# Score passes of the second attention with 128 rows, and its programs joined to the region of its projection

### What is the reference?

```python
def mixer_fox_nsa(h, w_in, b_f, cmp_pe, cmp_w1, cmp_w2, w_out):
    ...
    proj = h @ w_in
    ...
    o_fox = fox_attention(fq.reshape(hd), fk.reshape(hd), fv.reshape(hd), log_f)
    ...
    return jnp.concatenate([o_fox, o_nsa], axis=-1) @ w_out

# fox, for each head:  softmax(q @ k.T / sqrt(64) + c[t] - c[s], causal) @ v
# nsa, for each head:  gate0 * softmax(q @ kc.T, 31 blocks) @ vc
#                    + gate1 * softmax(q @ ks.T, causal) @ vs
#                    + gate2 * softmax(q @ kw.T, causal) @ vw, all with a linear bias in distance
```

### What does the change do?

There are four edits. Each score tile's low pass takes all 128 rows of the query tile and stands right behind its high pass; for fox this needs the keys' low part in both halves of the rows, so the projection writes it twice, the odd heads' copy in a tile that overlays the first half of `mixed`. The attention's programs are put in the projection's block: the barrier between them goes, and explicit waits take its place, with the PSUM pairs of the projection shifted by two. The clearing of used semaphores moves to the last block. In the first mixer's input projection, the sum for the bonus (TensorE) and its use (VectorE) come one group of the projection later.

```diff
-            if s == 23:
+            if s == 24:
                 scan.bonus(dve, 0)
...
-            if s == 22:
+            if s == 23:
                 scan.bonus_sum(pe, 0)
...
+        self.fk_lo = self.fk_lo[0], nc.alloc_sbuf_tensor_at("fk_low_odd", [P, FOX_H // 2, T], F32R, offset=mixed_at)
...
-                [(halves[e], a.fk_hi[halves[e], 2 * i + e, :], a.fk_lo[halves[e], i, :]) for e in range(2)]
+                [(halves[e], a.fk_hi[halves[e], 2 * i + e, :], a.fk_lo[e][halves[half], i, :]) for e in range(2) for half in range(2)]
...
+                if s == first_of[5]:
+                    dve.wait_ge(mapped, 1)
...
+    n_low = sum(len(parts_of(s)[1]) for s in parted)
+    keys_ready = [(low, n_low), (kept_gates, 3), (kc_low, 1), (picked, 1), (steep_low, 1)]
+    return keys_ready, freed(n_panels - 2), freed(n_panels - 1), (cut, 3), (kept_gates, 3)
...
-        with nc.Block() as block:
-
-            @block.sync
-            def _(sp):
-                k.clear_given_back(sp)
...
-                        made = [(e, t, *parts(e, t)) for e, t in group]
-                        for e, t, out, q, hi, lo in made:
-                            if kind == "fox":
-                                h = 2 * i + e
-                                pe.matmul(out, a.pick[:, h:h + 1].broadcast_to([P, P]), a.steep[:, 0:(t + 1) * P], start=True, stop=False)
-                            pe.matmul(out, q, hi, start=kind != "fox", stop=False)
-                        for e, t, out, q, hi, lo in made:
-                            last = pe.matmul(out, q[rows_of(e)], lo, start=False, stop=True)
...
+                    if kind == "fox":
+                        h = 2 * i + e
+                        pe.matmul(out, a.pick[:, h:h + 1].broadcast_to([P, P]), a.steep[:, 0:n], start=True, stop=False)
+                    pe.matmul(out, q, hi, start=kind != "fox", stop=False)
+                    return pe.matmul(out, q, lo, start=False, stop=True)
...
+            for wait in keys_ready + [banks_free]:
+                pe.wait_ge(*wait)
+            scores(0)
+            scores(1)
+            for s in range(n_steps):
+                if s == 0:
+                    pe.wait_ge(*values_ready)
...
+            dve.wait_ge(*dist_ready)
+            dve.wait_ge(*gates_ready)
...
+            pool.wait_ge(*projected)
+            pool.wait_ge(*values_ready)
...
-                    attn_project(k, t, block, a, x, [(taken, KT)])
-        attention(k, a, mixed)
+                    t.take_pairs(2)
+                    parts = attn_project(k, t, block, a, x, [(taken, KT)])
+                    attention(k, a, mixed, block, (k.panel_used, k.first_panel["attn_out"]), parts)
```

More of the change, by code:

```diff
@@ L1518, in __init__ @@
         self.vs, self.vw = f.sb("vs", [P, TT, P]), f.sb("vw", [P, TT, P])
-        self.fk_lo = f.sb("fk_low", [P, FOX_H // 2, T], F32R)
+        self.fk_lo = f.sb("fk_low", [P, FOX_H // 2, T], F32R), None
         self.steep = f.sb("steep", [P, T], F32R)
@@ L1525, in __init__, with add_early @@
         self.pick = f.sb("pick", [P, FOX_H], F32R)
-    def add_early(self, nc, f):
+    def add_early(self, nc, f, mixed_at):
+        self.fk_lo = self.fk_lo[0], nc.alloc_sbuf_tensor_at("fk_low_odd", [P, FOX_H // 2, T], F32R, offset=mixed_at)
         self.b_f, self.nq_scale = f.sb("b_f", [FOX_H, 1]), f.sb("nq_scale", [P, NSA_H // 2])
@@ L2089, in _, with attention @@
                 dve.tensor_tensor(a.kc_lo[:], ps[:, 6:8, 0:32], a.kc_hi[:], ALU.subtract).then_inc(kc_low, 1)
-def attention(k, a, heads):
+    n_low = sum(len(parts_of(s)[1]) for s in parted)
+    keys_ready = [(low, n_low), (kept_gates, 3), (kc_low, 1), (picked, 1), (steep_low, 1)]
+    return keys_ready, freed(n_panels - 2), freed(n_panels - 1), (cut, 3), (kept_gates, 3)
+def attention(k, a, heads, block, projected, parts):
     nc, ps = k.nc, k.ps
+    keys_ready, banks_free, values_ready, dist_ready, gates_ready = parts
     steps = [("cmp", i) for i in range(NSA_H // 2)] + [("fox", i) for i in range(FOX_H // 2)]
@@ L2404, in attention_layer, with _, scores, tile @@
-def attention_layer(k, mixed):
+        @block.tensor
+        def _(pe):
+            def scores(s):
+                kind, i = steps[s]
+                if s:
+                    pe.wait_ge(lowered, 2 * TT * s)
+                g = i // 2
+                def tile(e, t):
+                    at = slice(t * P, (t + 1) * P)
+                    q = (a.fq if kind == "fox" else a.nq)[:, 2 * i + e, at]
+                    if kind == "cmp":
+                        out = ps[:, 3 * e, t * 32:(t + 1) * 32]
+                        pe.matmul(out, q, a.kc_hi[:, g, :], start=True, stop=False)
+                        return pe.matmul(out, q, a.kc_lo[:, g, :], start=False, stop=True)
+                    bank, c = s_at[e][t]
+                    n = (t + 1) * P
+                    hi, lo = {"fox": (a.fk_hi[:, 2 * i + e, 0:n], a.fk_lo[e][:, i, 0:n]), "slc": (a.ks_hi[:, g, 0:n], a.ks_lo[:, g, 0:n]),
+                              "win": (a.kw_hi[:, g, 0:n], a.kw_lo[:, g, 0:n])}[kind]
+                    out = ps[:, bank, c:c + n]
+                    if kind == "fox":
[3 more added lines that the diff above has]
+                    return pe.matmul(out, q, lo, start=False, stop=True)
+                for group in ([(0, 1)], [(1, 3), (0, 3)], [(1, 2), (0, 2)], [(1, 0), (0, 0)], [(1, 1)]):
+                    if group == [(1, 1)]:
+                        pe.wait_ge(crossed, s + 1)
+                    for e, t in group:
+                        last = tile(e, t)
+                    if group == [(0, 1)]:
+                        last.then_inc(crossed, 1)
+                last.then_inc(scored, 1)
+            def turn(n):
+                s, i, _, _ = pieces[n]
+                cmp = steps[s][0] == "cmp"
+                for u in sorted({2 * s + i} if cmp else {2 * s + part[0] for part in piece_parts[i]}):
+                    pe.wait_ge(scaled, u + 1)
+                    if not cmp:
+                        pe.wait_ge(scaled_a, scaled_apart(u))
+                        pe.wait_ge(scaled_v, scaled_apart(u))
+                if n >= 2:
+                    _, _, who, shows = pieces[n - 2]
+                    pe.wait_ge(out_of_bank[who], shows)
+                bank = turn_bank + n % 2
+                if cmp:
+                    u = (2 * s + i) % slots
+                    for t in range(TT):
+                        last = pe.transpose(ps[0:32, bank, t * P:(t + 1) * P], z[:, u, t * 32:(t + 1) * 32], k.ident[:])
+                else:
+                    for e, j, c in piece_parts[i]:
+                        for t in range(j, TT):
+                            at = z_at[t] + j * P
+                            last = pe.transpose(ps[:, bank, c + (t - j) * P:c + (t - j + 1) * P], z[:, (2 * s + e) % slots, at:at + P], k.ident[:])
+                last.then_inc(turned, 1)
+            def mix(s, j):
+                kind, i = steps[s]
+                if kind == "cmp" and j:
+                    return
+                if j == 0:
+                    for n in pieces_of(s)[-2:]:
+                        pe.wait_ge(out_of_bank[pieces[n][2]], pieces[n][3])
+                    if first_of_head(s) and heads_before[s]:
+                        pe.wait_ge(kept, heads_before[s])
+                first, final = first_of_head(s) and j == 0, last_of_head(s) and j in (0 if kind == "cmp" else TT - 1,)
+                for e in range(2):
+                    out = ps[rows_of(e), out_bank, :]
+                    if kind == "cmp":
+                        last = pe.matmul(out, a.vc[:, i // 2, :], w_T[0:32, e, 0:T], start=first, stop=final)
+                        continue
+                    v = {"fox": a.fv[:, j, (2 * i + e) * HD:(2 * i + e + 1) * HD] if kind == "fox" else None,
+                         "slc": a.vs[:, j, (i // 2) * HD:(i // 2 + 1) * HD], "win": a.vw[:, j, (i // 2) * HD:(i // 2 + 1) * HD]}[kind]
+                    last = pe.matmul(out[:, j * P:T], v, w_T[:, e, w_at[j]:w_at[j] + T - j * P], start=first, stop=final)
+                if j == TT - 1 or kind == "cmp":
+                    last.then_inc(mixed, 1)
+            for wait in keys_ready + [banks_free]:
[5 more added lines that the diff above has]
+                    pe.wait_ge(*values_ready)
+                for n in pieces_of(s):
+                    turn(n)
+                if s + 2 < n_steps:
+                    scores(s + 2)
+                for j in range(TT):
+                    mix(s, j)
@@ new lines, in _, with lower, weigh, add @@
+        @block.vector
+        def _(dve):
+            def lower(u):
+                s, e, at = u // 2, u % 2, u % slots
+                kind, h = steps[s][0], 2 * steps[s][1] + e
+                dve.wait_ge(scored, s + 1)
+                if s >= slots // 2:
+                    dve.wait_ge(turned, first_piece[s - slots // 2 + 1])
+                if kind == "cmp":
```

(125 more changed lines are left out.)

193 lines of the change are left out of this document (removed).

### Where does the old version spend its time?

One profiled execution on the slowest core, in us unless ns is written; L12 is line 12 of the kernel. 1 busy time (PEld: TensorE's weight loads), 2 busy tenths in 40 slices (PEclk: granted clock), 3 DMA queues, 4 the chain that ended last, 5 costly groups with the idle time before them and its releaser, 6 DMA issues. The chain is left out here.

```text
span 2012.2 us, 32823 instructions
## 1 busy us (share of the span) xinstructions
PE 1912.5 (95%) x13761; PEld 1543.2 (77%) x13761; DVE 912.0 (45%) x1344; ACT 747.7 (37%) x1259; POOL 222.5 (11%) x305
## 2 busy tenths in 40 slices
PE   7999888789999999999899899999999999999998
PEld 6776777657888888777755588888888888888887
DVE  5346666555433444465357555334322444343223
ACT  6533444243321332245357544222222553222222
POOL 3012665100000000000223200000130000000000
PEclk9999999999999999999789999999999899999999
DMA  5311000012323232532200022323233112322221
GB/s 180 102 63 64 4 4 3 11 42 84 105 84 105 84 105 84 108 93 87 76 1 1 1 84 84 100 89 96 76 114 96 60 43 85 104 84 95 84 89 69
DMA packets 152068, 147.97 MB, mean 74 GB/s; under 512 B 13532, under 2 KB 149882, under 8 KB 151930
## 3 DMA queue, kind: packets, MB, share of 16 engines
q1 hardware_dynamic: 151804, 145.91, 23.5%
q10 hardware_dynamic: 126, 0.04, 0.0%
HBM read 143.84 MB, written 2.10 MB: 73 GB/s over the span
## 5 line engine op out<-in xcount | busy, mean ns | idle before, releaser
L243 DVE TENSOR_TENSOR weight_low<-weight_ring,weight_high 128x2048 fp32r<-128x2048 f32 (+2 forms) x141 | 300.4, 2131 | 511.6 <-ACT weight_high L234 511.5
L234 ACT CAST weight_high<-weight_ring 128x2048 fp32r<-128x2048 f32 (+2 forms) x141 | 249.9, 1773 | 308.6 <-PE psum L263 307.4
L261 PE MATMUL psum<-tail_operand_high,weight_high 128*128 128x512 f32 (+1 forms) x768 | 292.6, 381 | 6.6 <-DVE tail_operand_low L2722 5.9
L263 PE MATMUL psum<-tail_operand_high,weight_low 128*128 128x512 f32 (+1 forms) x768 | 290.4, 378 | 0.0
L262 PE MATMUL psum<-tail_operand_low,weight_high 128*128 128x512 f32 (+1 forms) x768 | 290.3, 378 | 0.0
L261 PE MATMUL psum<-tail_hidden_high,weight_high 128*128 128x512 f32 (+1 forms) x520 | 183.2, 352 | 2.5 <-DVE tail_hidden_low L3168 2.5
L263 PE MATMUL psum<-tail_hidden_high,weight_low 128*128 128x512 f32 (+1 forms) x520 | 182.7, 351 | 0.0
L262 PE MATMUL psum<-tail_hidden_low,weight_high 128*128 128x512 f32 (+1 forms) x520 | 182.6, 351 | 0.0
L261 PEld LDWEIGHTS psum<-tail_operand_high,weight_high 128*128 128x128 f32 x768 | 145.3, 189 | 38.2 <-DVE tail_operand_low L2722 5.4
L262 PEld LDWEIGHTS psum<-tail_operand_low,weight_high 128*128 128x128 f32 x768 | 145.4, 189 | 29.7 <-issue 0.5
L263 PEld LDWEIGHTS psum<-tail_operand_high,weight_low 128*128 128x128 f32 x768 | 145.3, 189 | 29.4
(11 more groups left out here) (421 smaller groups left out, 3103.4 us busy)
## 6 DMA issues: line engine op xcount, KB each, us to landing
weight_ring<-in_w_ff SPq DMA_DIRECT2D x32, 1024.0 KB, 5.2
weight_ring<-in_ffn_w_gate SPq DMA_DIRECT2D x22, 1024.0 KB, 5.2
weight_ring<-in_ffn_w_up SPq DMA_DIRECT2D x22, 1024.0 KB, 5.3
weight_ring<-in_ffn_w_down SPq DMA_DIRECT2D x16, 768.0 KB, 4.4
weight_ring<-in_rw_in SPq DMA_DIRECT2D x11, 1024.0 KB, 5.4
weight_ring<-in_ffn_w_down SPq DMA_DIRECT2D x16, 640.0 KB, 4.0
weight_ring<-in_attn_w_in SPq DMA_DIRECT2D x9, 1024.0 KB, 5.5
weight_ring<-in_w_out SPq DMA_DIRECT2D x4, 1024.0 KB, 5.0
```

Of the source, the lines that this page charges most:

```text
L234: act.copy(self.w_hi[:, slot, 0:n], self.ring[:, slot, 0:n]).then_inc(self.panel_high, 1)
L243: dve.tensor_tensor(self.w_lo[:, slot, 0:n], self.ring[:, slot, 0:n], self.w_hi[:, slot, 0:n], ALU.subtract).then_inc(self.panel_low, 1)
L261: pe.matmul(out, w_hi, x_hi, start=start, stop=False)
L263: return pe.matmul(out, w_lo, x_hi, start=False, stop=stop)
```

### How fast was the old version?

| what | value |
|---|---|
| time, median of 3 | 2016.41 us |
| profiled execution, its own time | 2013.93 us |
| span in the trace | 2012.2 us |
| PE busy over the span | 1912.5 us (95%) |
| DVE, ACT, POOL busy | 912.0 (45%), 747.7 (37%), 222.5 (11%) us |
| 760 to 800 us (products of 512 columns): PE busy, matmuls, granted clock | 40.00 us, 173, 1.00 |
| 980 to 985 us (projection over, attention begins): PE busy, granted clock | 2.09 of 5 us, 0.62 |
| 985 to 1015 us (cmp steps): granted clock | 0.50 in each 5 us |
| 1015 to 1020, 1020 to 1025, 1025 to 1030, 1030 to 1035 us: granted clock | 0.87, 0.50, 0.50, 0.76 |
| 1040 to 1080 us: PE, DVE, ACT busy of 40 us, granted clock | 37.16, 28.21, 29.99, 1.00 |
| 1080 to 1120 us: the same | 36.56, 30.08, 28.76, 1.00 |

### What happened to the run time?

Change in run time: -1.1%.

The changed kernel takes 1991.81 us (median of seven runs, 1989.08 to 2001.7) against 2016.97 us for the kernel before in the same rounds (six of its runs at 2014.63 to 2017.26 us, and one at 3723.07 us). The ratio is 0.9893 with a 95% interval of 0.9869 to 0.9917, so it is faster by 1.1%; by the two medians it would be 1.2%. The changed kernel's runs lie in two groups, four at 1989 to 1992 us and three at 1999 to 2002; the profiled execution (1989.55 us, span 1987.8) is of the lower. The runs of the lower group have a mean granted clock of 0.982 to 0.983, those of the upper 0.976 to 0.978.

The account below looks back on a forecast made before the run. TensorE was taken to bound the kernel where the change acts. Boundary 4.8, passes 14 and bonus 2.9 sum to 21.7 us; with 1 us added for passes saved at the low clock, it predicted 1994 us, 1980 to 2006 holding 8 times in 10.

Parts of the forecast that it names:

- The passes in the steady steps: Scores of slc and win steps: four passes of each width take 2.5 us, 1.36 less; 1.0 us per step arrives.
- The passes in the cmp and fox steps: Attention's early steps: 0.5 us less in each of 4 cmp steps, 1.0 per fox step; 1 us more at low clock.
- That the clock would fall at the boundary: Before the second step's scores: clock falls again, as some 5 us of idleness remain; if it stayed high, 10 to 15 more.
- The boundary: Projection to attention: without the barrier, second scores start near 983.8 instead of 988.59, still held by VectorE's weight split; 4.8 us gained.
- The doubled low part of the fox keys: Attention's projection: doubled key low parts put short operations on VectorE where it is about half busy; costs nothing.
- The bonus sum: First mixer's input projection: TensorE's 2.9 us wait for the bonus operand goes, covered by a whole group of the projection.

### Why was the prediction right, and where it was not?

Predicted were 1994 us, from a gain of 21.7 us and 1 more for passes saved at the low clock; measured were 1991.81 us, ratio 0.9893. The main cause of the gain is the number of rows in the score passes. With 64 rows and the old order put back in the low passes, and all else of the change kept, the kernel takes 2014.85 us, 23.0 more than the changed kernel's 1991.81 and the same as the kernel before (ratio 0.9984, 0.9965 to 1.0002); the rest of the change gains at the barrier and the bonus sum about what it loses in the projection. With 128 rows in the old order of passes the scores of a step take 2.72 us, as in the new one, and the attention's trace is 0.6 us longer. That kernel's median is 2001.13 us, with runs from 1994 to 2002, so a few us for the order remain possible in the time.

- **The passes in the steady steps** (forecast: 1.36 us less in a step's scores, of which 1.0 us arrives): the size of what arrives was right, and the reading behind it only in part. The scores went from 3.86 to 2.73 us, 1.13 less, and the eight slc and win steps from 85.95 to 77.58 us, which is 1.05 us for each. The forecast took the two neighbouring passes of 64 rows, 0.43 us for both, as 0.21 each, and the excess in the passes of 128 rows ahead of them as the price of going back from 64 rows to 128. That changing the row count has a price was shown: where rows of 128 and 64 alternate at every pass, a pass of 512 columns takes 0.43 us from start to start, where all have 128 it takes 0.23. But both directions cost, about 0.2 us each, and the two passes of 64 rows ran at the same time, in the time of one: their common row lasts 0.50 us, as long as that of a single one. Neither reading enters the sum, which sets the measured 3.86 us against sixteen passes at estimated prices, 2.5 us; that estimate was 0.23 us too low. The Trainium skill states the rule on its page "TensorEngine Tiling (Array Packing)", under "Key Properties": changing the tiling mode, other than changing the tile within a mode, drains the engine. By that rule a step with fewer changes is shorter, and the trace agrees: 5.44, 3.87 and 2.72 us with sixteen, ten and one run of equal rows. The 3.87 us hold the overlap of three pairs of 64-row passes as well, worth an estimated 0.52 us by the passes' times at 128 rows.
- **The passes in the cmp and fox steps** (forecast: 2 + 4 us, and 1 more at the low clock): too small. They went from 66.53 to 57.38 us, 9.15 less, and the clock returned sooner. The forecast let it come back near 1033 us as before; it was at 0.84 from 1005 to 1010 us already and at 1.00 from 1020. With 64 rows and the old order put back it was still at 0.65 in 1040 to 1050 us, and these steps took 72.40 us. With 64 rows put back in the fox low passes alone, in the new order, cmp and fox steps take 76.85 us, 19.5 more, and it was at 0.50 in each 10 us from 990 to 1030.
- **That the clock would fall at the boundary** (forecast: yes, because some 5 us of idleness remain): right in the outcome, incomplete in the reason. In the changed kernel it fell while TensorE waited (0.77 from 980 to 985 us, 0.50 from 985). But with the idle stretch filled by matmuls the clock was 1.00 up to 990 us and 0.60 and 0.55 in the next two stretches of 10 us, and the attention from the second scores on was only 0.3 us shorter. So the clock falls in the cmp steps without that idleness too, with no wait of TensorE over 0.82 us there.
- **The boundary** (forecast: 4.8 us, as VectorE's weight split still holds the second scores): right. The way from the last product to the second scores went from 12.09 to 7.29 us, and with the barrier put back it was 12.20. The split ended at 984.77 us and not at 982.1 as forecast, as the projection ended 2.6 us later.
- **The doubled low part of the fox keys** (forecast: nothing, as VectorE is about half busy there): this step failed. The projection took 5.51 us more, and 4.3 of it are the doubled subtractions: with the low part written once, the way over the fox key panels was 38.66 us as before (38.67), and with it written twice 42.92. VectorE's busy share said nothing here. ScalarE's copies, VectorE's subtractions and the split of the next weight panel follow one another, and TensorE already waited 2.27 us for that chain before the change: it needed 13.75 us for a panel whose 48 products take 48 x 0.23 = 11.0 us. Of the four added pairs of subtractions, 1.41 us each, three stand in the chain ahead of TensorE's last wait on it, and their 4.2 us arrive in full. What causes the other 1.2 us stays open; a dip of the granted clock (0.66 from 930 to 935 us, 1.00 before) lies there.
- **The bonus sum** (forecast: 2.9 us): the mechanism was right, and the size too small. The idleness of 2.87 us is gone; from the key sum to the first product of the scan it went from 34.61 to 29.92 us, 4.69 less. The granted clock from 160 to 180 us was 0.91 before and is 1.00 now: right behind the wait, at 177.36 to 179.06 us, passes of 512 columns stood 0.42 to 0.43 us apart before, and at 0.23 us in the same place of the changed kernel. That fits the other 1.8 us but wasn't tried alone. The whole front came only 2.89 us sooner, as the key sum itself was 1.4 us later in this profile (161.59 against 160.17 us); over the profiles with this edit it stood at 160.13 to 163.25.

Added up, by the stretches of the trace, the passes gave 17.5 us where the forecast had 15, the boundary and the front what was forecast, and the projection lost 5.5: 19.7 us against 22.7. The profiled execution shows 24.4 us, but 4.7 of that lie in the stretch after the attention, whose code is unchanged and which varies from 866.4 to 873.7 us over eight profiles. So that the measured time came within 3 us of the forecast is in part luck: an error of 5.5 us was made up by terms that were too small and by the stretch after the attention, for which nothing was forecast. What sets the two groups of the changed kernel's times, near 1990 and near 2001 us, stays open: its trace at hand is of the lower group, and the median lies there by one run of seven. The two differ in the mean granted clock, 0.982 to 0.983 against 0.976 to 0.978. By an estimate, 0.005 of full speed over some 2000 us is about 10 us, the distance between the groups; where in the kernel the low clock stands longer isn't known.

### What carries over to other kernels?

Where passes of 64 and 128 rows are mixed, price each change of the row count by start-to-start times, here about 0.2 us for each change at full clock. Look, too, whether neighbouring passes of 64 rows in different halves run at the same time, as here: an order that puts many of them next to each other changes the row count seldom and keeps the overlap, and it needs no second copy. It wasn't tried here, so whether it would beat 128 rows everywhere is open. Low passes of 128 rows did away with the changes and saved time, and they cost nothing further where the operand is already in both halves. If the second copy has to be written, follow the chain of engines that writes it to the first wait of the bounding engine that ends on it, and don't judge by the busy share. A long stretch at the low clock isn't always due to the gap that stands ahead of it: fill the gap before building a plan on it.

### What did the runs show of the hardware that was not expected?

- Two neighbouring passes of 64 rows in different halves of the rows, with 512 columns and into different banks, run at the same time: the way from their start to the next pass, 1119.27 - 1118.84 = 0.43 us, is also that of a single 64-row pass between passes of 128 rows (1121.77 - 1121.34), and both rows last 0.50 us.
- A change between 128 and 64 rows costs about 0.2 us in either direction: 0.43 instead of 0.23 us from start to start with 512 columns, 0.31 instead of 0.12 with 256.
- A TensorE that is busy all the time may be at the low clock: 10.00 of 10 us busy with 0.50 granted (64-row passes, 1000 to 1010 us), and 8.51 of 10 with 1.00 (the changed kernel with the filled gap, 1010 to 1020 us). The Trainium skill says on its page "TensorE: Matmul & The Clock Gate", under "What's actually happening", that the gate is set by how busy the engine has been recently. The trace agrees only in part: by the busy time of the profile alone these two stretches would stand the other way round, and with 64-row low passes in the new order TensorE was busy 10.00 of 10 us and at 0.50 in each 10 us from 990 to 1040 us.
- Where 128 and 64 rows alternate at every pass, the clock was lower even in the steady steps: 0.83 from 1100 to 1110 us with PE busy 9.45 of 10, where the changed kernel had 1.00 in all of 1020 to 1180 us.
